# Decoder layer with gathered experts: the x of the dot products in two PSUM banks, all other work in four

### What is the reference?

```python
h = rmsnorm(x); P = h @ w_in
x = x + concat(rwkv(P), chunk_mlp(P)) @ w_out        # rwkv: delta-rule attention, 8 heads of 64
xt = rmsnorm(x)                                      # (T, 1024)
q = (xt @ wq).reshape(T, 8, 2, 128)                  # scores, top 16 of each half, top 16 of the sums
...                                                  # gives eidx (T, 128) and gate (T, 128)
u_rows = U[eidx]                                     # 128 rows of 1024 floats per token
act = gelu(einsum('tkd,td->tk', u_rows, xt)) * gate  # the experts' dot products
x = x + einsum('tk,tkd->td', act, V[eidx])
x = x + (p @ ple_w) * sigmoid(rmsnorm(x) @ ple_gate_w)
y = rmsnorm(x)
```

### Which lines change?

The tile px leaves SBUF and takes two PSUM banks, so the dot product reads U rows from SBUF and x from PSUM. The other uses of PSUM are spread over banks 0 to 3 in place of 0 to 5, two banks per attention half. So that the uses of a bank keep an order that works, TensorE issues MakT at the stage TI in place of TT, MrbT in merge 1 in place of TI, MrkT at the head of merge 3 in place of the end of merge 2, and U0 at the head of merge 5 in place of the end of merge 4; their readers on VectorE and ScalarE follow where needed.

```diff
--- before.py
+++ after.py
@@ -103,29 +103,24 @@
 
 
 HALF = lambda g: {
-    3 * g: [f"aT{g}", f"rT{g}", f"MakT{g}"] + [f"TXt{g}{m}" for m in range(1, LEVELS)] + [f"SR{g}0", f"dS{g}1"],
-    3 * g + 1: [f"bT{g}", f"MT{g}", f"MrbT{g}"] + [f"TX{g}{m}" for m in range(1, LEVELS - 1)] + [f"U1{g}", f"dS{g}0", f"Y{g}"],
-    3 * g + 2: [f"kT{g}", f"M{g}", f"X{g}1", f"X{g}2", f"MrkT{g}", f"X{g}3", f"X{g}4", f"U0{g}", f"X{g}5", f"WT{g}", f"SR{g}1"],
+    2 * g: [f"aT{g}", f"kT{g}", f"MT{g}", f"MakT{g}"] + [f"{kind}{g}{m}" for m in range(1, LEVELS) for kind in ("X", "TXt")] + [f"WT{g}", f"SR{g}0", f"SR{g}1", f"Y{g}"],
+    2 * g + 1: [f"bT{g}", f"rT{g}", f"M{g}", f"MrbT{g}", f"TX{g}1", f"TX{g}2", f"MrkT{g}", f"TX{g}3", f"TX{g}4", f"U0{g}", f"U1{g}", f"dS{g}0", f"dS{g}1"],
 }
-SETUP_USES = {0: ["s_sk"], 1: ["s_ws0"], 2: ["s_ws1"], 3: ["s_vec"], 4: [], 5: []}
-TAIL_USES = {
-    0: ["t_xT0", "gate0"], 1: ["t_xT1", "gate1"], 2: ["ple0"], 3: ["ple1"], 4: ["t_pT"], 5: [],
-}
+SETUP_USES = {0: ["s_sk"], 1: ["s_ws0"], 2: ["s_ws1"], 3: ["s_vec"]}
+TAIL_USES = {0: ["t_xT0", "gate0"], 1: ["t_xT1", "gate1"], 2: ["t_pT", "ple0"], 3: ["ple1"]}
 _IN = {b: [f"xT{b}"] + [f"win{c}" for c in range(6) if c % 2 == b] for b in (0, 1)}
 _OUT = {b: [f"zT{b}"] + [f"wout{b}"] + [f"x2T{b}"] for b in (0, 1)}
 _Q = {2 + b: [f"q{g}" for g in range(PAIRS) if g % 2 == b] for b in (0, 1)}
-_Q |= {4 + b: [f"sc{g}" for g in range(PAIRS) if g % 2 == b] for b in (0, 1)}
+_Q |= {b: [f"sc{g}" for g in range(PAIRS) if g % 2 == b] for b in (0, 1)}
 FRONT_USES = {
-    0: _IN[0] + HALF(0)[0] + _OUT[0],
-    1: _IN[1] + HALF(0)[1] + _OUT[1],
-    2: ["sh0", "spatial"] + HALF(0)[2] + _Q[2],
-    3: ["sh1", "loraT", "g_lora"] + HALF(1)[3] + _Q[3],
-    4: ["sh2", "w_lora", "cum"] + HALF(1)[4] + _Q[4],
-    5: ["sh3", "a_lora", "pl"] + HALF(1)[5] + _Q[5],
+    0: _IN[0] + ["sh2", "w_lora", "cum"] + HALF(0)[0] + _OUT[0] + _Q[0],
+    1: _IN[1] + ["a_lora", "pl"] + HALF(0)[1] + _OUT[1] + _Q[1],
+    2: ["sh0", "sh3", "g_lora"] + HALF(1)[2] + _Q[2],
+    3: ["sh1", "loraT", "spatial"] + HALF(1)[3] + _Q[3],
 }
 SAMPLE_USES = {
-    0: _IN[0] + _OUT[0], 1: _IN[1] + _OUT[1], 2: _Q[2], 3: ["loraT", "g_lora"] + _Q[3],
-    4: ["w_lora"] + _Q[4], 5: ["a_lora"] + _Q[5] + ["eT"],
+    0: _IN[0] + ["w_lora"] + _OUT[0] + _Q[0], 1: _IN[1] + ["a_lora"] + _OUT[1] + _Q[1],
+    2: ["g_lora"] + _Q[2], 3: ["loraT"] + _Q[3] + ["eT"],
 }
 
 
@@ -217,7 +212,8 @@
             return sems[name]
 
 
-        bank = [ctx.enter_context(nc.psum_tensor(f"bank{k}", [P, 512], F32)) for k in range(6)]
+        bank = [ctx.enter_context(nc.psum_tensor(f"bank{k}", [P, 512], F32)) for k in range(4)]
+        px = ctx.enter_context(nc.psum_tensor("peer_x", [P, D], F32))
         acc = [ctx.enter_context(nc.psum_tensor(f"peer_acc{k}", [P, 512], F32)) for k in range(2)]
 
 
@@ -275,7 +271,6 @@
         gate = sb("gate", [P, HK])
         eidx = sb("eidx", [P, HK], U32)
 
-        px = sb("px", [P, D])
         pgate = sb("pgate", [P, HK])
         sidx = sb("sidx", [P, NS], U32)
         accv = sb("accv", [P, D])
@@ -940,24 +935,24 @@
                     after_read(pe, i, f"{nm}{g}")
                 product("MT", B, A)
                 product("M", A, B)
-                yield f"h{g}_TT"
+                yield f"h{g}_TI"
                 product("MakT", K, A)
-                yield f"h{g}_TI"
-                product("MrbT", B, R)
                 v = xm[:, 2 * DA:3 * DA]
                 for m in range(1, LEVELS):
                     yield f"h{g}_merge{m}"
+                    if m == 1:
+                        product("MrbT", B, R)
+                    if m == 3:
+                        product("MrkT", K, R)
+                    if m == 5:
+                        after_read(pe, i, f"MakT{g}")
+                        heads4(i, f"U0{g}", lambda b, h, hh: mm(hv(b, h), hd(MakT[g], h), hv(v, hh), start=True, stop=True), g)
                     pe.wait_ge(sig(f"CT{g}_ready"), (LEVELS - 1) * i + m)
                     heads4(i, f"X{g}{m}", lambda b, h, hh: mm(hd(b, h), hd(CT[g], h), hd(TIg, h), start=True, stop=True), g)
                     after_read(pe, i, f"X{g}{m}")
                     heads4(i, f"TXt{g}{m}", lambda b, h, hh: mm(hd(b, h), hd(XXg, h), hd(TTg, h), start=True, stop=True), g)
                     if m < LEVELS - 1:
                         heads4(i, f"TX{g}{m}", lambda b, h, hh: mm(hd(b, h), hd(TTg, h), hd(XXg, h), start=True, stop=True), g)
-                    if m == 2:
-                        product("MrkT", K, R)
-                    if m == 4:
-                        after_read(pe, i, f"MakT{g}")
-                        heads4(i, f"U0{g}", lambda b, h, hh: mm(hv(b, h), hd(MakT[g], h), hv(v, hh), start=True, stop=True), g)
                 yield f"h{g}_solve"
                 after_read(pe, i, f"U0{g}")
                 after_read(pe, i, f"TXt{g}{LEVELS - 1}")
@@ -1173,7 +1168,7 @@
                     link(fn(feat[:, F_PX, :], feat[:, F_PX, :], ACT.Exp))
                     b = see(act, i, "pl")
                     has_read(i, "pl", fn(PL[:, :, :].rearrange("p h q -> p (h q)"), b[0:64, 0:2 * H], ACT.Exp))
-                    act.wait_ge(sig("bank4_read"), count(i, "cum")[1] + 1)
+                    act.wait_ge(sig("bank0_read"), count(i, "cum")[1] + 1)
                     act.sem_inc(sig("exps_ready"), 1)
                     yield "masked_v"
                     act.wait_ge(sig("hats_ready"), i + 1)
@@ -1624,6 +1619,8 @@
                     yield f"h{g}_merge{m}"
                     if m == 1:
                         keep("MrbT")
+                    if m == 3:
+                        keep("MrkT")
                     yield f"h{g}_update{m}"
                     if m < LEVELS - 1:
                         b = see(ve, i, f"TX{g}{m}")
@@ -1634,8 +1631,6 @@
                         after_read(ve, i, f"TX{g}{m}")
                         after_read(ve, i, f"TXt{g}{m}")
                         tt(h4(CTg), h4(MT[g]), mask(m_level[:, m + 1, :]), ALU.mult).then_inc(sig(f"CT{g}_ready"), 1)
-                    if m == 2:
-                        keep("MrkT")
                 STg = ST[:, 4 * g:4 * g + 4, :]
                 for q in range(2):
                     p0, p1 = CH * q, CH * q + CH
```

### Where does the old version spend its time?

How to read it: one execution, slowest core, us unless ns; L and a number is a source line. 1 busy time by engine, 2 the same in 40 slices (tenths; PEclk the granted TensorE clock), 3 DMA queues, 4 the chain that set the end, 5 groups by cost and what they waited for, 6 DMA issues and landing times. The chain is left out here.

```text
span 4024.8 us, 39323 instructions
## 1 busy us (share of the span) xinstructions
PE 2989.4 (74%) x11794; PEld 1697.2 (42%) x11794; DVE 3012.1 (75%) x6485; ACT 865.8 (22%) x1753; POOL 2400.1 (60%) x2129
## 2 busy tenths in 40 slices
PE   6757787678786788778777778688777878653875
PEld 3743455236532455236532455236432555211531
DVE  2458886788578986888678976888578975888582
ACT  2111212231121312221131211231131211220112
POOL 1017775577556775577556765577556765575550
PEclk9879899998989899989999999989998899986678
DMA  5069999999999999999999999999999999998975
GB/s 165 32 232 404 348 367 396 399 371 361 373 359 416 349 377 378 386 365 364 389 373 416 341 381 356 386 360 354 387 378 416 336 376 361 377 352 296 352 279 198
DMA packets 453858, 1399.43 MB, mean 348 GB/s; under 512 B 44130, under 2 KB 55682, under 8 KB 453651
## 3 DMA queue, kind: packets, MB, share of 16 engines
q0 software_dynamic: 297216, 1082.26, 69.9%
q1 hardware_dynamic: 156434, 314.66, 21.1%
HBM read 1386.84 MB, written 9.93 MB: 347 GB/s over the span
## 5 line engine op out<-in xcount | busy, mean ns | idle before, releaser
L700 POOL DMA_INDIRECT uring<-in_peer_u_dram,eidx x1024 | 1196.2, 1168 | 929.6 <-issue 528.3
L712 POOL DMA_INDIRECT vring<-in_peer_v_dram,eidx x1024 | 1172.2, 1145 | 596.1 <-PE peer_acc L1038 302.1
L1038 PE MATMUL peer_acc<-vring,dg 128*128 128x512 f32 x2368 | 1229.6, 664 | 353.9 <-ACT dg L1086 324.3
L1737 DVE CUSTOM_DVE_ANT_0 uring<-uring,px 128x1024 f32<-128x1024 f32 x1024 | 1240.1, 1222 | 64.2 <-DMA uring<-in_peer_u_dram,eidx 39.7
L1038 PEld LDWEIGHTS peer_acc<-vring,dg 128*128 128x128 f32 x2368 | 477.0, 213 | 946.7 <-issue 541.1
L795 PE MATMUL bank<-wbuf,xT 128*128 128x512 f32 (+3 forms) x1440 | 665.0, 605 | 210.4 <-DMA wbuf<-in_w_in_dram 134.2
L1730 DVE SCALAR_TENSOR_TENSOR accv<-vring,pact,accv 128x1024 f32<-128x1024 f32 x424 | 545.5, 1287 | 73.8 <-issue 70.4
L795 PEld LDWEIGHTS bank<-wbuf,xT 128*128 128x128 f32 (+1 forms) x1440 | 258.7, 189 | 604.3 <-issue 268.7
L900 PE MATMUL bank<-xT,wbuf 128*128 128x128 f32 (+1 forms) x2304 | 293.9, 285 | 53.9 <-DMA wbuf<-in_peer_wq_dram 51.5
L900 PEld LDWEIGHTS bank<-xT,wbuf 128*128 128x128 f32 x2304 | 286.0, 205 | 78.6 <-DMA wbuf<-in_peer_wq_dram 63.5
L1086 ACT ACTIVATE dg<-ident,pact 128x128 f32<-128x128 f32 x592 | 200.4, 392 | 483.4 <-DVE pact L1718 483.0
(11 more groups left out here) (296 smaller groups left out, 3199.5 us busy)
## 6 DMA issues: line engine op xcount, KB each, us to landing
wbuf<-in_w_in_dram SPq DMA_DIRECT2D x198, 512.0 KB, 11.6
wbuf<-in_peer_wq_dram SPq DMA_DIRECT2D x144, 512.0 KB, 9.5
wbuf<-in_w_out_dram SPq DMA_DIRECT2D x72, 512.0 KB, 10.6
wbuf<-in_ple_gate_w_dram SPq DMA_DIRECT2D x72, 512.0 KB, 7.0
uring<-in_peer_u_dram,eidx POOLq DMA_INDIRECT x1024, 7.6
vring<-in_peer_v_dram,eidx POOLq DMA_INDIRECT x1024, 7.8
wbuf<-in_ple_w_dram SPq DMA_DIRECT2D x18, 512.0 KB, 10.7
ms<-in_shift_mu_dram SPq DMA_DIRECT2D x9, 896.0 KB, 10.5
```

The source lines that it names most:

```text
L700: gp.indirect_dma_start(uring[:, s, :], None, peer_u, expert_rows(n, j)).then_inc(sig(f"u{s}_full"), 16)
L712: gp.indirect_dma_start(vring[:, s, :], None, peer_v, expert_rows(n, j)).then_inc(sig(f"v{s}_full"), 16)
L1038: last = mm(acc[c][:, :], dg[:, n % 2, at, :], vring[:, s, c * 512:(c + 1) * 512], start=(n + at == 0), stop=(n == UNITS - 1 and j == pe_e ...
L1737: v.tensor_tensor_reduce(out=uring[:, s, :], in0=uring[:, s, :], in1=px[:, :], scale=1.0, scalar=0.0, op0=ALU.mult, op1=ALU.add, accum_out ...
```

### How long did it take before?

| what | before |
|---|---|
| time, median of three runs (lowest to highest) | 4033.65 us (4009.45 to 4044.3) |
| profiled execution, span of its core | 4024.8 us |
| PE / PEld busy | 2989.4 us (74%) / 1697.2 us (42%) |
| DVE busy | 3012.1 us (75%) |
| ACT busy | 865.8 us (22%) |
| POOL busy | 2400.1 us (60%) |
| DMA | 1399.43 MB, mean 348 GB/s |
| POOL gathers of U / of V, 1024 each: mean of one | 1168 ns / 1145 ns |
| one 64x128 by 64x128 matmul of an attention product | 272 ns |

### Did it help?

The kernel now needs 0.58% more time.

The changed kernel takes 4059.47 us (median of 10 runs, 4042.68 to 4075.08), beside 4037.3 us (median of 10) for the kernel before. The ratio is 1.0058 with a 95% interval of 1.0039 to 1.0076: slower by about 22 us. The profiled execution spans 4056.4 us.

A forecast was written before the change was run, and what follows sets the result against it. The prediction took DMA bytes, and the chain of weights, TensorE, ScalarE and VectorE sharing those engines, to set the pace. It summed 4034 - 10 (gathers) - 7 (dot product) + 10 (late products) to about 4025 us, range 3955 to 4065 us.

The forecast's parts named there:

- a fifth of 48 products: TensorE's products issued a stage later: a fifth of 48 each cost VectorE four 0.27 us matmuls, about 10 us slower.
- The slow alternative named in the forecast: All 48 later products stall VectorE 1.1 us, 53 us in all, about 4085 us; slower by over 1% had chance 0.13.
- sooner gathers: GpSimd gathers no longer held up by the dot product: 0 to 20 us booked, 10 us in the sum.
- a shorter dot product: VectorE's 1024 dot products each 14 ns shorter with x in PSUM: 14 us of work, perhaps half showing, 7 us.
- The mechanism on GpSimd: With x in PSUM the dot product has one SBUF operand left and holds up gathers no longer.
- The reading of a full DMA: DMA busy share 0.98 at 376 GB/s in 1188 to 1642 us: bytes help set the pace, gathers issued sooner would not.
- Fewer banks: Four PSUM banks in place of six add few waits, as most uses now sharing a bank already wait on each other.

### Why the prediction missed

The forecast was 4025 us, a small gain; the kernel became slower, 4059.47 us at a ratio of 1.0058 (1.0039 to 1.0076), inside the range given and on the wrong side of no change.

**The main cause is that TensorE issues masked attention products later, so that VectorE waits for them.** The products are called MakT, MrbT and MrkT; each is formed for two halves of four heads in eight blocks, 16 times. VectorE's idle time ahead of masking a product went from 4.6 to 76.6 us. With MrbT and MrkT issued early again, and all else of the change kept, the kernel took 4007.67 us, a ratio of 0.9927 (0.9906 to 0.9948): the late issue costs 4059.47 - 4007.67 = 52 us, 1.3%. MrbT alone is most of it: with only that product one stage earlier the kernel took 4022.33 us (0.9959). With px in SBUF in both, late against early issue was 4087.32 against 4040.39 us, 47 us. The granted TensorE clock, as a mean of the whole kernel, does not explain it: over the runs it was 0.887 in the changed kernel, 0.888 in the kernel before and 0.889 with MrbT and MrkT early.

**The step that failed: a late product was priced at its own matmuls, and only a fifth of them counted.** The forecast booked 10 us: a fifth of 48 products, at four matmuls of 0.27 us (the trace has eight, overlapping, in 1.16 us, which is nearly the same sum). Measured, the late issue cost 47 to 52 us. A stage on TensorE does not begin with the product. At the head of merge 1 TensorE first forms an expert sum, 3.56 us in the trace, and for the second half also the first half's merge; VectorE waited 56.2 us for the 16 MrbT, 3.5 us each, not 1.1. By this trace some 1.6 us of the 3.56 are the clock, an estimate: it was granted at 0.56 there, and four such matmuls took 1.98 us after work without a gap. MrkT added 14.7 us, all in the second half, MakT nearly nothing (at most 1.2 us). Before the change MrbT filled time in which TensorE waited anyway: there it lay ahead of an expert sum for which TensorE was still idle 6.72 us.

The slow alternative named in the forecast was that all 48 products stall VectorE for their own 1.1 us, 53 us and 4085 us in all. It had the stall right, and the size of the loss by luck: 32 of the products were waited for, for 71 us, and part of that only took the place of other waits. It was given a small chance, and left out what px in PSUM gives back.

**What a wait of VectorE costs.** VectorE is busy equally long in the changed kernel and in the one with MrbT and MrkT early, 3006.8 and 3004.5 us, so the time between them is idle time of VectorE. Its waits for products were 76.6 and 5.5 us, 71 us apart; its whole idle time in the profiled executions, span less busy time, was 1049.6 and 992.0 us, 58 us apart, and the medians are 52 us apart. Part of the new waiting thus took the place of other waiting: for ScalarE's results, ahead of multiplying them by the gates, VectorE waited 103.9 us with late products and 113.0 us with early ones.

**px in PSUM was sized too small.** The forecast booked 10 us for sooner gathers and 7 us for a shorter dot product, 17 us in all. Measured against the same kernel with px in SBUF it gave 4087.32 - 4059.47 = 28 us with late products (23 us by the ratios to the kernel before), and 4040.39 - 4007.67 = 33 us with early ones (31 us by the ratios). The mechanism on GpSimd was right: the mean U gather went from 1148 ns with px in SBUF to 1033 ns with px in PSUM, and of the gathers begun 0.1 to 0.9 us into a dot product 285 of 285 took over 1.0 us in the kernel before, and 3 of 323 in the changed one. The Trainium skill, SBUF — State Buffer, section "Who interferes with whom", says that a VectorE instruction with two inputs in SBUF contends with a GpSimd instruction that reads SBUF, and one with at most one such input, outside the 2-port modes, does not. The trace agrees, since gathers are still held by the weighted V sum with its two SBUF tensors: 282 of the 312 begun 0.1 to 0.9 us into one took over 1.0 us, and the held ones end 0.8 us after it. How the gain divides was not tried alone. In the two traces with early products VectorE's dot products took 1240.7 us with px in SBUF and 1231.9 us with px in PSUM, its idle time ahead of them went from 63.8 to 53.0 us, and ahead of the weighted V sums from 72.1 to 46.8 us; so most of the gain is less waiting, not the dot product's own time. What VectorE waits for ahead of the V sums the profile does not show. With late products part of the gain is less waiting for products, 88.8 us with px in SBUF and 76.6 us with px in PSUM.

**The reading of a full DMA was wrong.** The forecast took a DMA share of 0.98 at 376 GB/s as the pace of the body, together with the chain and VectorE, and held that gathers issued sooner would not move it. The byte count is the same in every run, 1399.43 MB, and yet the times lie between 4007.67 and 4116.21 us; in the same window, 1188 to 1642 us, the kernel with early products and px in PSUM moved 381 GB/s at a share that still read 0.98. The share says that transfers were always under way, not that no more could be moved.

**Fewer banks were judged right.** Four banks with early products and px in SBUF took 4040.39 us, a ratio of 1.0003 (0.9984 to 1.0023). The reason given, that uses which came to share a bank already wait on each other, holds only in part: TensorE waited 23.1 us in that kernel for the bank of MrbT, and not at all for it in the kernel before.

In parts, from the kernel before to the changed one: four banks 0.0%, late products 1.1 to 1.3%, px in PSUM -0.6 to -0.8%, together 0.6%.

What stays open is why the same wait has different prices. With MrbT alone late on six banks and px in SBUF, VectorE waited 58.6 us for it and the kernel lost 0.4% (0.2 to 0.6%), while on four banks with px in PSUM, taking it back removed 56 us of waiting and gave 1.0%. In the one profiled execution of each kernel the two prices are alike: VectorE's idle time rose from 1012.7 to 1046.7 us in the first case and fell from 1049.6 to 1016.9 us in the second. But the profiled execution of the kernel before was a quick one, 4024.8 us where its medians are 4034 to 4039 us, so this does not settle it.

### What carries over to other kernels?

When a producer engine runs a fixed program, a piece of work that moves by one stage is delayed by all that stands ahead of it in the new stage, and not only by its own length; look in the timeline for what comes first there, and whether the consumer reads in that stage. If work must move for want of a buffer, first ask which piece has an idle gap ahead of it: here a product that is formed 16 times, moved back by one stage, turned a loss of 0.6% into a gain of 0.4%. And a high DMA share is no proof of a limit on bytes; compare the GB/s of stretches with the same share.

### What did the runs show of the hardware beyond what was expected?

- VectorE operations that read two SBUF tensors hold up a gather on GpSimd that begins while they run. In the kernel before, one begun at 1905.61 us took 3.38 us in place of 0.94: such an operation (64x256, 1905.43 to 1905.85 us) was running, and the dot product and a weighted V sum followed it back to back. The held gathers ended 0.8 us after the operation that held them. With one of the two operands in PSUM the hold is gone: in the kernel before all 42 gathers that began 0.1 to 0.4 us into a 128x512 operation on two SBUF tensors took over 1.0 us, and none of the 18 that began so into one reading PSUM and SBUF.
- A gather that begins together with the operation mostly escapes: in the kernel before 7 of the 129 that began within 0.05 us of a dot product's start took over 1.0 us, and all 132 that began 0.05 to 0.15 us after it.
- The dot product over 1024 elements with one operand in PSUM took 1215 ns, and 1222 ns with both in SBUF. The copy of 1024 elements from SBUF took 788 ns into SBUF in the kernel before and 1222 ns into PSUM in the changed one, as this line of its VectorE groups by shape shows; it runs eight times in the kernel:

```profile
L1657 DVE COPY peer_x<-z 128x1024 f32<-128x1024 f32 x8 | 9.8, 1222 | 0.2 <-issue 0.2
```
